# Routing the first token tile beside the stick-breaking heads, and weighing, evicting and storing the one-hot gates in another way

## The edit

Eight things change together.

1. Tile 0 of the stick-breaking attention is computed between the steps of the scan and the memory attention (`stick0`); the later stage keeps key and query tiles for queries 1 to 3, 1152 columns instead of 1280.
2. In that later stage the suffix sums take fp32r operands in two parts (`nkhi`, `nklo`).
3. Projection, norm, queries, key scores and `route(0)` of tile 0 run between the six heads of the stick-breaking stage; the row gathers of tile 0 start there.
4. `route` looks at 50 pairs of the 256 (those whose ranks multiply to 16 at most).
5. `hot` makes one step beside each block, and ScalarE weighs every step.
6. One ScalarE operation evicts a step, walking the first keys outside and the tokens inside.
7. Gates lie in DRAM by chunks of 32 tokens; a chunk is stored in one transfer of 2 MB and read back for 4 first keys at once.
8. `uhi` and `ulo` have four buffers instead of two, ScalarE makes `uhi` two blocks ahead, gathered rows have 8 buffers instead of 4, and the loops of the score blocks are unrolled on SP, ACT, DVE and POOL; SBUF places are written out.

The core of the diff, cut:

```diff
-R = [(0, 2), (2, 8), (12, 17), (21, 25)]
-H = [(8, 12), (17, 21), (25, 29)]
+UR = 8
+ROUTE_AT = [0, 0, 36, 72]
+ROUTE_U, ROUTE_DOTS = 18, 14
+HOT_AT = [20, 56, 92]
+REST_AT = 108
+EARLY_DOTS = 16
+AHEAD = 2
+CHUNK_T = 32
...
-    gates_d = nc.dram_tensor("gates_scratch", [NK, P, TD], F32).ap()
+    gates_d = nc.dram_tensor("gates_scratch", [P, CHUNKS_G, NK, CHUNK_T], F32).ap()
...
# SyncE: gates to DRAM and back
-                sp.dma_start(gates_d[bass.ds(piece * n, n), :, tt * P:(tt + 1) * P].rearrange("i j t -> j i t"),
-                             stage[e][:, bass.ds(at * n, n), :]).then_inc(s["gate_stored"], 16)
+                sp.wait_ge(s["g_free"], 4 * (c + 1) + 2)
+                sp.dma_start(gates_d[:, c, :, :], stage[e][:]).then_inc(gate_stored[e], 16)
...
-                sp.dma_start(gring[:, k, :], gates_d[i]).then_inc(g_in[k], 16)
+                sp.dma_start(gring[:, e], gates_d[:, :, bass.ds(4 * g, 4), :]).then_inc(g_in[e], 16)
...
# TensorE: suffix sums of a stick-breaking head
-                for j in range(NT):
-                    for i in range(j, NT):
-                        last = mm(sbk[:, SB_AT[j] + (i - j) * P:SB_AT[j] + T - j * P],
-                                  (from_on if i == j else ones)[:], nk[:, h % 2, SB_AT[i]:SB_AT[i] + T - i * P],
-                                  i == j, i == NT - 1)
+                def twice(a, n, which, b, first, last):
+                    mm(sbk[:, a:a + n], which[:], hi[:, b:b + n], first, False)
+                    return mm(sbk[:, a:a + n], which[:], lo[:, b:b + n], False, last)
+                twice(0, 384, from_onr, 0, True, False)
...
+            scores(0)
+            project0(0)
+            scores(1)
+            project0(1)
+            kept(0)
+            turn0(0)
+            scores(2)
+            turn0(1)
+            queries0(0)
+            kept(1)
+            queries0(1)
+            values(0)
+            key_scores0(0)
...
# ScalarE: weighing and eviction
-            def weigh(q, a, tt, n):
+            def weigh(n):
...
-                    ins = a_(hotB[:, 1, i, :], hotB[:, 1, i, :], ACT.Copy,
-                             scale=rT[:, 2, bass.ds(8 * each * q + (8 * n + i - 8 * each * a), 1)])
-                ins.then_inc(s["hotB_odd"], 1)
+                    ins = a_(hotB[:, n % 2, i, :], hotB[:, n % 2, i, :], ACT.Copy, scale=rT[:, 2, 8 * (n % 16) + i:8 * (n % 16) + i + 1])
+                ins.then_inc(s["hotB_ready"], 1)
...
-                for e in range(2):
-                    ins = a_(stage[e].rearrange("j i t -> j t i")[:, bass.ds(8 * each * q + (8 * n - 8 * each * a), 8), :],
-                             psum[:, 4 + 2 * k:6 + 2 * k, :].rearrange("p b (t i) -> p (b t) i", t=4)[
-                                 :, :, 64 * e:64 * (e + 1)], ACT.Copy)
-                ins.then_inc(s["g_free"], 1)
+                by_key = psum[:, 4 + 2 * k:6 + 2 * k, :].rearrange("p b (t i) -> p i (b t)", t=4)
+                a_(stage[c % 2][:, :, 8 * (n % 4):8 * (n % 4) + 8], by_key, ACT.Copy).then_inc(s["g_free"], 1)
...
+            for i in range(NK - 4):
+                if i in softs:
+                    softmax(softs[i])
...
+                if i + AHEAD < NK:
+                    upper_u(i + AHEAD)
...
+                    if 0 < n <= 16:
+                        stage_gates(16 * tt + n - 1)
+                if i:
+                    activations(i - 1)
...
+                    if -1 < n + 1 < 16:
+                        weigh(16 * tt + n + 1)
...
# VectorE: routing and one-hot steps
-                link(v.tensor_tensor(cand[:], top[:, :, 0, :].unsqueeze(3).broadcast_to([P, PH, TOPK, TOPK]),
-                                     top[:, :, 1, :].unsqueeze(2).broadcast_to([P, PH, TOPK, TOPK]), ALU.add))
+                link(*[v.tensor_tensor(cand[:, :, PAIR_AT[a]:PAIR_AT[a] + TOPK // (a + 1)], second[:, :, 0:TOPK // (a + 1)],
+                                       first[:, :, a:a + 1].broadcast_to([P, PH, TOPK // (a + 1)]), ALU.add) for a in range(5)],
...
-                    top16(t, [(cand[:, h].rearrange("p a b -> p (a b)"), best[:, h, :], pos[:, h, :]) for h in range(i, i + 4)])
+                    top16(t, [(cand[:, h, 0:PAIRS], best[:, h, :], pos[:, h, :]) for h in range(i, i + 4)])
...
+                    up_to(lowered_at(t, at[0]), begun[0] + ROUTE_DOTS * min(at[0], TICKS) // TICKS)
...
-                    if e == 0:
-                        dve.wait_ge(s["hotC_ready"], turn)
-                        v.tensor_tensor(hotB[:, 0], hotB[:, 0], rT[:, 2, tokens].unsqueeze(2).broadcast_to([P, 8, P]),
-                                        ALU.mult).then_inc(s["hotB_even"], 1)
...
+                one_hot(0)
+                for n in range(16):
+                    up_to(HOT_AT[tt] + n + 1, 0)
+                    if n < 15:
+                        one_hot(n + 1)
+                    up_to(0, dotted[0] + 1)
```

More of the change, by code:

```diff
@@ L207, in trunk @@
[L207 to L229, removed]
@@ L405, in _ @@
                     for k in range(4):
                         load_v(k, k)
[L407 to L412 removed]
+            for e in range(2):
+                sp.wait_ge(gate_stored[e], 16 * (CHUNKS_G // 2))
+            for e in range(2):
+                load_g(e, e)
+            sp.wait_ge(s["dot_ready"], HK)
@@ L413, in _, with turn @@
             for k in range(4):
                 sp.wait_ge(act_stored[k], 32)
-                load_w(k, k)
-            pass_u(PASSES - 2)
+                load_a(k, k)
             store_act(3, NK - 5)
+            def turn(q, last):
+                for r in range(8):
+                    if last and r >= 4:
+                        return
+                    k = r % 4
+                    sp.wait_ge(s["v_split"], 8 * q + (r + 1))
+                    sp.wait_ge(s["wf_ready"], 8 * q + (r + 1))
+                    sp.sem_inc(s["slot_go"], 1)
+                    load_v(k, 8 * q + (r + 4))
+                    load_a(k, 8 * q + (r + 4))
+                    if k == 3 and not last:
+                        load_g(r // 4, 2 * q + (r // 4 + 2))
@@ L531, in _ @@
+            for j in range(UR, HK):
+                gather(v_rows, HK + j, "vrow_free", j - UR + 5)
         @block.tensor
@@ L789, in values @@
-                last.then_inc(s["av_full"], 1)
-            scores(0)
-            for h in range(SB_H):
-                if h < SB_H - 1:
-                    scores(h + 1)
-                kept(h)
-                if h:
-                    values(h - 1)
+                if c and e == 0:
+                    pe.wait_ge(s["ysb_ready"], c)
+                o = psum[HD * e:HD * (e + 1), 6, 0:TD]
+                w = wt[:, h % 2, :]
+                mm(o, vrow[:, 0, HD * h:HD * (h + 1)], w[:, 0:384], True, False)
@@ L807, in _, with project0, turn0 @@
             early, late = (0, 1, 2, 6, 7), (3, 4, 5)
-            pe.wait_ge(s["wout_in"], 16)
+            def project0(half):
+                if half == 0:
+                    pe.wait_ge(s["wout_in"], 16)
+                    pe.wait_ge(s["ymix_ready"], 5)
+                    pe.wait_ge(s["stick0_dve"], 4 + SC)
+                pe.wait_ge(s["b7_free"], half)
+                project(half, early + late).then_inc(s["o_full"], 1)
+            def turn0(half):
+                pe.wait_ge(s["h2row_ready"], 1)
+                pe.wait_ge(s["b7_free"], 2 + half)
+                for i in range(4):
+                    c = 4 * half + i
+                    last = nc.tensor.transpose(psum[:, 7, i * P:(i + 1) * P], h2row[:, 0, c * P:(c + 1) * P], ident[:])
+                last.then_inc(s["h2t0_full"], 1)
@@ new lines, in queries0, with key_scores0 @@
+            def queries0(part):
+                pe.wait_ge(s["b7_free"], 4 + part)
+                if part == 0:
+                    pe.wait_ge(s["wq_in"], 16)
+                for h in range(4 * part, 4 * part + 4):
+                    for c in range(DC):
+                        last = mm(psum[:, 7, (h % 4) * P:(h % 4 + 1) * P], wq[:, c, h * P:(h + 1) * P],
+                                  h2T0[:, c, :], c == 0, c == DC - 1)
+                last.then_inc(s["pq0_full"], 1)
+            def key_scores0(i):
+                pe.wait_ge(s["b7_free"], 6 + i)
+                if i == 0:
+                    pe.wait_ge(s["tables_in"], 32)
+                for c in range(2):
+                    r_ = slice(HD * c, HD * (c + 1))
+                    for h in (2 * i, 2 * i + 1):
+                        a = (2 * (h % 2) + c) * P
+                        last = mm(psum[:, 7, a:a + P], pq0[r_, h, :], keysT[r_, h, :])
+                    if c == 0:
+                        other_rows(last)
+                last.then_inc(s["sco_full"], 1)
@@ new lines, in _ @@
+            scores(0)
[11 more added lines that the diff above has]
+            key_scores0(0)
+            scores(3)
+            key_scores0(1)
+            kept(2)
+            key_scores0(2)
+            values(1)
+            key_scores0(3)
+            scores(4)
```

(154 more changed lines are left out.)

1024 lines of the change are left out of this document (509 added, 515 removed).

## The computation

```python
z = einsum("bhqd,bhkd->bhqk", qb, kp) * scale              # stick-breaking, per 128 queries
log_keep = where(strict, log_sigmoid(-z), 0.0)
suffix = cumsum(log_keep, axis=3, reverse=True) - log_keep
w = where(strict, exp(log_sigmoid(z) + suffix), 0.0)       # y_sb = w @ v
...
x = x + concat([y_ssd, y_sb, y_mem]) @ w_out
h2 = rmsnorm(x, norm2_g)
q = (h2 @ wq).reshape(t, 8, 2, 64)
scores = einsum("thcd,hcnd->thcn", q, keys)                # 128 keys on each side
s_top, i_top = top_k(scores, 16)
cand = s_top[:, :, 0, :, None] + s_top[:, :, 1, None, :]   # 16 x 16 pairs
best, pos = top_k(cand.reshape(t, 8, 256), 16)
eidx = i_top[first of pos] * 128 + i_top[second of pos]
gates = softmax(best)
act = gelu(einsum("thkd,td->thk", u_tab[eidx], h2))
x = x + einsum("thk,thkd->td", gates * act, v_tab[eidx])
```

## Where the time went without the edit

| | before |
|---|---|
| median of 3 runs | 1761.22 us (1755.71 to 1762.46) |
| the profiled execution | 1756.99 us, span of its trace 1755.3 us |
| mean granted clock of TensorE | 0.967 of full speed |
| busy: PE, DVE, ACT, POOL | 1598.4, 1218.9, 660.7, 506.8 us |
| DMA | 402.98 MB, mean 230 GB/s |
| first wq block on TensorE | from 401.99 us on |
| first block of `down` | from 1213.49 us on |

### Profiler output for the unedited kernel

The page is one execution under the profiler, slowest core; times in us unless marked ns, Lnnn a source line. Parts: engine busy times, 40 slices in busy tenths (PEclk is TensorE's granted clock), DMA queues, the critical chain, the costliest instruction groups (busy, mean ns, idle before and its releaser), DMA issues.

```text
span 1755.3 us, 26062 instructions
## 1 busy us (share of the span) xinstructions
PE 1598.4 (91%) x7931; PEld 1352.1 (77%) x7931; DVE 1218.9 (69%) x2080; ACT 660.7 (38%) x1039; POOL 506.8 (29%) x612
## 2 busy tenths in 40 slices
PE   8999889899898998888987798866999999999998
PEld 4877445369887898878987688866888888888886
DVE  4403523118999877998779967756887878888885
ACT  2103445114433365433563246622333333333332
POOL 4542002000042311223211221244653433444340
PEclk9899789999999999999998999998999999999999
DMA  5222040011497755998558895599999999999995
GB/s 205 72 72 92 6 156 1 0 60 49 122 297 226 232 192 176 293 303 270 179 187 241 255 322 186 187 371 331 371 396 339 342 335 344 352 361 353 354 349 207
DMA packets 187082, 402.98 MB, mean 230 GB/s; under 512 B 16272, under 2 KB 114576, under 8 KB 186512
## 3 DMA queue, kind: packets, MB, share of 16 engines
q1 hardware_dynamic: 150160, 268.02, 44.9%
q0 software_dynamic: 36864, 134.23, 21.8%
HBM read 347.67 MB, written 54.53 MB: 229 GB/s over the span
## 4 chain that ended last, share of the span: by engine, by line
PE 35%; DVE 25%; issue 7%; ACT 6%; DMA 2%; SPq 1%; ACTq 1%; DVEq 1%; POOL 0%; POOLq 0%
PE psum L972 30%; DVE ulo L1534 5%; PE psum L534 5%; DVE urow L1539 4%; DVE hotB L1645 3%; ACT uhi L1212 2%; ACT hotB L1239 2%; SPq L359 1%; DVE cand L1610 1%; DVE cand L1613 1%; ACT stage L1248 1%; DVE routed L1616 1%; DMA urow<-in_u,idx 1%; DVE h2row L1539 1%; DVE itop L1579 1%
## 5 line engine op out<-in xcount | busy, mean ns | idle before, releaser
L534 PE MATMUL psum<-hhi,uhi 128*128 128x384 f32 x1024 | 358.9, 351 | 37.6 <-ACT uhi L1212 37.6
L534 PE MATMUL psum<-hlo,uhi 128*128 128x384 f32 x1024 | 352.6, 344 | 0.0
L1309 ACT ACTIVATE vhi<-vraw 128x1024 fp32r<-128x1024 f32 x128 | 136.0, 1062 | 305.1 <-PE psum L972 298.7
L534 PE MATMUL psum<-hhi,ulo 128*128 128x384 f32 x1024 | 207.1, 344 | 44.8 <-DVE ulo L1534 44.5
L1534 DVE TENSOR_TENSOR ulo<-h2T,uhi 128x1024 fp32r<-128x1024 f32 x128 | 156.8, 1225 | 122.6 <-ACT uhi L1212 117.0
L972 PE MATMUL psum<-vhi,wlo 128*128 128x512 f32 x768 | 236.5, 389 | 0.0
L972 PE MATMUL psum<-vlo,whi 128*128 128x512 f32 x768 | 236.4, 389 | 0.0
L972 PE MATMUL psum<-vhi,whi 128*128 128x512 f32 x768 | 236.4, 389 | 0.0
L534 PEld LDWEIGHTS psum<-hhi,uhi 128*128 128x128 f32 x1024 | 201.1, 196 | 42.6 <-ACT uhi L1212 42.5
L534 PEld LDWEIGHTS psum<-hhi,ulo 128*128 128x128 f32 x1024 | 179.9, 190 | 57.9 <-DVE ulo L1534 57.7
L516 POOL DMA_INDIRECT urow<-in_u,idx x96 | 106.9, 1113 | 391.9 <-DVE urow L1539 377.1
(11 more groups left out here) (258 smaller groups left out, 2269.6 us busy)
## 6 DMA issues: line engine op xcount, KB each, us to landing
h2T<-in_uT SPq DMA_DIRECT2D x128, 512.0 KB
vraw<-in_v SPq DMA_DIRECT2D x128, 512.0 KB
acts_scratch<-act_s SPq DMA_DIRECT2D x128, 192.0 KB
gring<-gates_scratch SPq DMA_DIRECT2D x128, 192.0 KB
aring<-acts_scratch SPq DMA_DIRECT2D x128, 192.0 KB
gates_scratch<-wring SPq DMA_DIRECT2D x24, 512.0 KB
gates_scratch<-stage SPq DMA_DIRECT2D x24, 512.0 KB
wring<-in_chunks SPq DMA_DIRECT2D x23, 512.0 KB, 4.0
```

The costliest lines, as they stand in the source:

```text
L534: return nc.tensor.matmul(out, lhsT, rhs, start=start, stop=stop)
L1309: a_(vhi[:, k, :], vraw[:, k, :], ACT.Copy).then_inc(s["vhi_ready"], 1)
```

## A guess before measuring

It took VectorE to bind blocks beside a routing and TensorE the value sums. Score blocks of 694 us for 783, less about 5 us lost in the value sums, made 84 us less: about 1675 us, within 1630 to 1725.

## Timing with the edit

New time over old: 0.9455, so faster.

The changed kernel takes 1663.61 us (median of 4 runs, 1659.67 to 1671.96), where the kernel before takes 1761.84 us beside it; the ratio is 0.9455, 95% interval 0.9413 to 0.9498, so about 98 us are gone. The forecast was 1675 us. The profiled execution took 1663.77 us, with a span of 1661.9 us.

What follows compares the result with a forecast made beforehand.

Steps and rivals of the forecast that it cites:

- The value sums are TensorE's and stay as they are: Value sums after the score blocks: TensorE binds them, 535.30 us busy in 542; they may lose about 5 us.
- the 5 us put down for gates read back in pieces of 512 bytes: Value sums: they may lose about 5 us, as gates now arrive in pieces of 512 bytes.
- The score blocks start where they did: Start of the expert-score blocks: stays near 436 us, routing tile 0 filling VectorE while TensorE needs less for suffix sums.
- Blocks beside a routing go from 5.4 to 5.3 us: Score blocks while a tile is routed: VectorE binds, 5.4 us a block before; 54 blocks beside three routings at 5.3 us.
- One-hot blocks at 6.4 us: Score blocks beside one-hot steps: 48 blocks at 6.4 us each, where a block and step took 6.6 us before.
- The price put on ScalarE's step: ScalarE's one-hot step: gains four weighings on average, 1.2 us, has one eviction in place of two, stays near 6 us.
- Other blocks at 4.6 us: Score blocks beside neither a routing nor a one-hot step: 22 blocks at 4.6 us each.
- The way to a slower kernel: ScalarE's eviction doubles to 4.3 us, 90 us more, plus 20 us of DMA in value sums: about 1785 us; slower 0.06.
- 694 us for the score blocks in place of 783: All score blocks: 54 at 5.3 us, 48 at 6.4 and 22 at 4.6 make 694 us; before, 783 (430 to 1213 us).

Runs made afterwards that it cites:

- The old one-hot step as a whole: Changed kernel with even steps weighed by VectorE, weighing ahead of the eviction, two evictions, two slots for the parts of u and no lead: 1716.90 us.
- half the weighing in the old order: Changed kernel with VectorE weighing even steps and ScalarE weighing an odd step ahead of the eviction of the step before it: 1662.66 us.

## Afterwards

### Why the prediction was right about the direction and the size, and where its steps missed

The main cause: in the kernel before, VectorE's work and engines that could not run ahead held up the blocks of expert scores, and the changed kernel runs nearly all of them at TensorE's pace. From the first to the 124th block 759.8 us became 634.7. Undone one at a time, the parts of that give within those blocks: candidate lists of 256 instead of 50 pairs, 28 us (1695.5 us in all, 32 above the changed kernel's 1663.6); tile 0 routed beside the blocks, 26 us (1675.7 us in all, 12 above, because the blocks then start 17 us earlier); two slots and no lead for the parts of u, 17 us (1686.2 us, 22 above). Undone together they take back 79 of the 98 us (1742.6 us): 78 within the blocks and 17 behind them, less 15 by an earlier start. The old one-hot step as a whole, slots included, costs 53 us (1716.9 us), 50 of them within the blocks. The 78 us, the 33 that the old step has there beyond the slots' 17, and the 18 that an eighth of the gate stores takes off the blocks of the kernel before come near the 125 us in question; no run undoes all of it at once.

Point by point:

- The value sums are TensorE's and stay as they are: right. From their first matmul to the end of the span 542 us passed before and 543 after, with TensorE busy for 535.30 and 535.94 of them. Of the 5 us put down for gates read back in pieces of 512 bytes, a price that no row gave, at most 1 appeared, with DMA at 0.94 in both. The Trainium skill, "DMA: Bandwidth & Descriptors", section "Specifications", gives 512 bytes as the smallest transfer at full rate; the trace agrees as far as it goes: the stage moved 334 GB/s with these pieces, and 342 with pieces of 1536 bytes.
- The score blocks start where they did, since TensorE needs less for the suffix sums there: wrong. The first Gelu came at 474.39 us instead of 447.34. Moving tile 0's routing out of the stick-breaking stage gave 17 of the 27 us back. The other 10 are there before that stage begins: its first scores start at 251.47 us instead of 241.24. Tile 0's own stick-breaking now stands between the steps of the scan ahead of it, but no run undoes that alone. The suffix sums did not get cheaper either: they kept TensorE busy for 42.3 us instead of 35.4, at a mean granted clock of 0.84 in the stage instead of 0.94, and it waited another 10.3 us for their lower part. I had counted busy times of engines in a stage that is a chain of short operations: TensorE was busy there for 33.30 of 50 us (305 to 355 us), at a clock of 0.64.
- Blocks beside a routing go from 5.4 to 5.3 us: the direction was right, the size far off. The 5.4 itself was low, as it came from 58 us beside routing 2: over the whole of routings 2 and 3 a block took 5.7 and 6.8 us before. After, they have their 18 blocks in 80 and 77 us, 4.4 and 4.3 us each, and routing 1 in 93; together 250 us, where 286 were forecast. VectorE did bind them before: TensorE's rows wait for its lower part of u, and with the gate stores cut to an eighth the stretch beside routing 2 took the same 113 us while DMA fell from 0.95 to 0.79. But I took the shorter lists as a correction, although 8 rows cost 9 us less per tile, and gave the slots and the lead no term at all.
- One-hot blocks at 6.4 us: they take 5.95, TensorE's own time, 285 us in all instead of 307. The price put on ScalarE's step, near 6 us, was too high: 58.22 us busy in the 14.4 blocks of the row before make 4.1 a block, and after it is busy for 72.65 of 95 us in 16 blocks, 4.5 a block. A single eviction takes 1.0 us instead of twice 1.07. Neither move is what gave the pace, though: with VectorE weighing the even steps again the kernel takes 1663.6 us, with two evictions 1660.1. Before, ScalarE waited for the next step's comparison with the eviction behind it (34.1 us from 600 to 695 us), VectorE for the upper part of u that came after (18.6), TensorE for the eviction (7.8). The old step as a whole, with two slots and no lead, brings these waits back.
- Other blocks at 4.6 us, 101 us in all: 103 measured.
- The way to a slower kernel, an eviction that doubles because it reads PSUM across tokens, did not happen: see the end of this text.

That the sum came out within 12 us is luck, since its misses were opposed. It took 694 us for the score blocks in place of 783, counted from 430 us on. From the first matmul of the first block to that of the value sums 650 us passed, 44 less. Against them stand a start 26 us later than before and 12 us that the sum counted as blocks though none ran: before, that first matmul started at 442.24 us, not at 430. The value sums lost 1 us instead of 5.

What stays open: which parts of the old one-hot step make its ring of waits (evictions alone, half the weighing alone, and half the weighing in the old order do not); what the unrolled loops and the suffix sums in two parts are worth, which no run undid; and how much of the last blocks' gain is the gates' stores. With an eighth of the store bytes the kernel before lost 19 us, mostly there, so up to that much may be the stores' place and form; the changed kernel was not run with the old stores.

### What to carry to other kernels

When one engine lowers operands for another in between its own work, look at who waits for the lowered operand before you look at busy shares: two slots and no lead let a hitch of one engine reach the next, and two more slots and a lead of two blocks were worth 22 us here. Shortening the lists that an engine scans, where the search can be bounded beforehand (50 of 256 pairs), was worth 32 us, more than what was moved between engines in these runs. Work moved ahead into a stage made of short dependent operations isn't free because the engines look idle there: 26 us saved behind cost 17 in front.

### What the runs showed of the hardware

In these copies ScalarE paid for the stride of what it writes, not of what it reads. 1024 elements read from PSUM at a stride of 512 bytes and written to SBUF in runs of 8 took 1005 ns, no more than a copy of 1024 in sequence from SBUF to SBUF (1050 ns, the upper part of u). 512 elements read from PSUM in runs of 64 and written at a stride of 128 bytes took 1157 ns, and at 512 bytes 1040 to 1134 ns, where 512 in sequence on both sides took 610 ns (the key scores). The Trainium skill, "SBUF — State Buffer", section "Door 1: The DMA port swizzle", says that SBUF has lines of 16 bytes and that each access to a new line pays; the writes here agree with it. The same place says that non-contiguous access to PSUM slows matmuls down; ScalarE's reads show nothing of the kind.

A fall of the clock cost some 6 us in routing 1. TensorE's timeline in the changed kernel (start, us):

```profile
544.53 7.62 PE L502 MATMUL psum<-keysT,pqT 64*128 64x128 f32 x32
...
552.57 0.52 PE L502 MATMUL psum<-hlo,uhi 128*128 128x384 f32 x1
552.89 0.52 PE L502 MATMUL psum<-hhi,uhi 128*128 128x384 f32 x1
...
559.28 0.33 PE L502 MATMUL psum<-hhi,uhi 128*128 128x384 f32 x1
559.46 0.33 PE L502 MATMUL psum<-hlo,uhi 128*128 128x384 f32 x1
...
733.57 4.16 PE L502 MATMUL psum<-keysT,pqT 64*128 64x128 f32 x32
```

TensorE had waited 2.85 us for VectorE and run eight matmuls. Then it multiplied keys with 64 of 128 rows, 32 records in 7.62 us, at a granted clock of 0.50 from 544.5 to 552 us, the lower of the clock's two levels (1.2 of 2.4 GHz). The next block starts with records 0.32 us apart (0.59 from 552 to 559 us), the one after with 0.17 (1.00). At the same place in routing 2 no wait stands ahead, and the same 32 records took 4.16 us at a clock of 1.00. So these matmuls do not bring the fall by themselves, and what differs ahead of them is the wait; no run changes that alone. Between the two Gelus around the set 14.5 us pass in routing 1, in routing 2 only 8.5.
